# A transposing transfer in place of eight matmuls and a copy for the feature-major operand

### What is the reference?

```python
def layer_norm(x, g, b):
    mu = x.mean(-1, keepdims=True)
    var = jnp.square(x - mu).mean(-1, keepdims=True)
    return (x - mu) * lax.rsqrt(var + LN_EPS) * g + b

def hybrid_mixer(x, ...):
    u = x @ w_in                      # 1024 -> 2568: q, k, v, gates, output gate, pooling
    q, k = silu(causal_conv(u[q, k]))
    h = mlstm_chunkwise(q, k, v, i_pre, f_pre)
    y_m = sigmoid(u[o]) * head_norm(h)
    y_p = multiscale_pool(u[p])
    return concatenate([y_m, y_p]) @ w_out

def reference(x, ...):
    for l in range(4):
        mix = hybrid_mixer(x, ...)
        x = layer_norm(ALPHA * x + mix, ln1_g[l], ln1_b[l])
        x = layer_norm(ALPHA * x + square(relu(x @ w_ff1[l])) @ w_ff2[l], ln2_g[l], ln2_b[l])
    return x
```

### What does the change do?

The steps `tr0`, `tr1` and `tr2` move from TensorE and ScalarE to SP. SP waits for the cast tile and issues one transposing transfer from XH straight to XB. They take no PSUM bank and no unit of TensorE's time in the planner, and whoever reads XB waits for the transfer's semaphore. The planner leaves 18 units instead of 8 between the last transfer of a segment and its first reader, and 10 units instead of 0 between a transfer and the next tile's second half of the norm. The cast of the next tile waits for the transfer before it, because XH is one buffer for each norm.

```diff
-    ready = [(("tr0", 0, s, 3), 8)] if l == 0 else [(("tr2", l - 1, s, 3), 8)]
+    ready = [(("tr0", 0, s, 3), 18)] if l == 0 else [(("tr2", l - 1, s, 3), 18)]
...
-        prev = [(k("tr", c - 1), 0)] if c and not last else []
+        prev = [(k("tr", c - 1), 10)] if c and not last else []
...
-            w.append(Want("tr%d" % which, l, s, c, -1, 2, [(k("lna"), 20)]))
+            w.append(Want("tr%d" % which, l, s, c, -1, 0, [(k("lna"), 20)]))
...
-                    w.append(Want("f1", l, s, (q, j), b, 8, [(("tr1", l, s, 3), 8)]))
+                    w.append(Want("f1", l, s, (q, j), b, 8, [(("tr1", l, s, 3), 18)]))
...  (sp_program)
+                elif kind in ("tr0", "tr1", "tr2"):
+                    w = int(kind[2])
+                    n = g * 4 + i
+                    t = s * 4 + i
+                    q.wait_ge(act_xh[w], n + 1)
+                    e.dma_start_transpose(out=XB[:, :, t * 128:(t + 1) * 128], in_=XH[1 if w == 2 else 0][:, :]).then_inc(xb_landed[w], 16)
...  (pe_program)
-                elif kind in ("tr0", "tr1", "tr2"):
-                    w = int(kind[2])
-                    n = g * 4 + i
-                    ps = bank(banks[0], act_xb[w], n + 1)[:, :].bitcast(BF16).rearrange("p (k t) -> p k t", t=128)
-                    q.wait_ge(act_xh[w], n + 1)
-                    xh = XH[1 if w == 2 else 0]
-                    for k in range(8):
-                        ins = e.transpose(out=ps[:, k, :], in_=xh[:, k * 128:(k + 1) * 128], identity=IDENTB[:, :])
-                    ins.then_inc(full[banks[0][0]], 1)
...
-                    q.wait_ge(act_xb[1], g * 4 + 4)
+                    q.wait_ge(xb_landed[1], 16 * (g * 4 + 4))
...  (act_program)
-                        if n:
-                            pl, ps_ = divmod((n - 1) // 4, 4)
-                            done(q, "tr%d" % w, pl, ps_, (n - 1) % 4)
-                        elif w == 1:
-                            done(q, "tr0", 0, 3, 3)
+                        q.wait_ge(xb_landed[w], 16 * n)
+                        if w == 1:
+                            q.wait_ge(xb_landed[0], 16 * 16)
                         q.wait_ge(dve_ap[w], 2 * n + 2)
                         e.activation(out=XH[w - 1][:, :], in_=XF[:, s * 4 + i, :], func=AF.Identity).then_inc(act_xh[w], 1)
-                elif kind in ("tr0", "tr1", "tr2"):
-                    w = int(kind[2])
-                    t = s * 4 + i
-                    ps = bank(banks[0])[:, :].bitcast(BF16).rearrange("p (k t) -> p k t", t=128)
-                    e.activation(out=XB[:, :, t * 128:(t + 1) * 128], in_=ps, func=AF.Identity).then_inc(act_xb[w], 1)
```

More of the change, by code:

```diff
@@ L101, in k @@
             return (kind + str(which), l, s, i)
-        prev = [(k("tr", c - 1), 0)] if c and not last else []
+        prev = [(k("tr", c - 1), 10)] if c and not last else []
         if which == 0:
             w.append(Want("cast0", l, s, c, -1, 0, prev))
-            w.append(Want("tr0", l, s, c, -1, 2, [(k("cast"), 8)]))
+            w.append(Want("tr0", l, s, c, -1, 0, [(k("cast"), 8)]))
             continue
@@ L181, in take @@
         return bk, uses[bk] - 1
-    n_banks = {"gt2": 2, "oo": 2, "dc": 2, "gt0": 0, "hn": 0, "cast0": 0, "lns1": 0, "lna1": 0, "lns2": 0, "lna2": 0}
+    n_banks = {"gt2": 2, "oo": 2, "dc": 2, "gt0": 0, "hn": 0, "cast0": 0, "lns1": 0, "lna1": 0, "lns2": 0, "lna2": 0, "tr0": 0, "tr1": 0, "tr2": 0}
     while True:
@@ L385, in build @@
         act_xh = {w: sem(f"act_xh{w}") for w in (0, 1, 2)}
-        act_xb = {w: sem(f"act_xb{w}") for w in (0, 1, 2)}
+        xb_landed = {w: sem(f"xb_landed{w}") for w in (0, 1, 2)}
         act_hr = sem("act_hr")
@@ L399, in xb_in @@
             if l == 0:
-                q.wait_ge(act_xb[0], s * 4 + 4)
+                q.wait_ge(xb_landed[0], 16 * (s * 4 + 4))
             else:
-                q.wait_ge(act_xb[2], ((l - 1) * 4 + s) * 4 + 4)
+                q.wait_ge(xb_landed[2], 16 * (((l - 1) * 4 + s) * 4 + 4))
         def done(q, kind, l, s, i):
@@ L767, in act_program @@
                     q.wait_ge(x_landed[s], 16 * 4)
-                    if n:
-                        done(q, "tr0", 0, (n - 1) // 4, (n - 1) % 4)
+                    q.wait_ge(xb_landed[0], 16 * n)
                     e.activation(out=XH[0][:, :], in_=XF[:, n, :], func=AF.Identity).then_inc(act_xh[0], 1)
```

### What did one profiled run look like?

How to read it: one execution, slowest core, us unless ns; L and a number is a source line. 1 busy time by engine, 2 the same in 40 slices (tenths; PEclk the granted TensorE clock), 3 DMA queues, 4 the chain that set the end, 5 groups by cost and what they waited for, 6 DMA issues and landing times.

```text
span 3568.7 us, 48210 instructions; the slowest of 8 cores (3528.3 to 3568.7 us)
## 1 busy us (share of the span) xinstructions
PE 3063.2 (86%) x14858; PEld 1424.9 (40%) x15154; DVE 1697.8 (48%) x3994; ACT 1069.0 (30%) x1744; POOL 778.3 (22%) x1378
## 2 busy tenths in 40 slices
PE   4688789878988889888898988989889888898997
PEld 2333333334443344443343433444334434444443
DVE  1334635453535536355353644446453563536535
ACT  4232323232232423224232332424223232332111
POOL 1331132231131221312222131311313113131000
PEclk8889978989999999999999999999989999999998
DMA  9466877756666446545454554645546445544653
GB/s 191 56 93 94 119 104 92 101 83 91 84 80 87 72 71 86 82 71 84 71 84 71 95 84 60 97 71 88 83 67 95 72 72 83 83 73 76 112 77 77
DMA packets 283504, 306.31 MB, mean 86 GB/s; under 512 B 12120, under 2 KB 274936, under 8 KB 283256
## 3 DMA queue, kind: packets, MB, share of 16 engines
q0 software_dynamic: 272512, 269.04, 53.2%
q1 hardware_dynamic: 10744, 34.17, 3.2%
HBM read 563.56 MB, written 8.65 MB: 160 GB/s over the span
## 4 chain that ended last, share of the span: by engine, by line
PE 68%; DVE 12%; issue 7%; DMA 5%; ACT 5%; POOL 1%; DVEq 1%; ACTq 0%; SPq 0%; POOLq 0%
PE PS L741 21%; PE PS L750 20%; PE PS L637 10%; PE PS L724 5%; PE PS L679 5%; PE PS L667 3%; DMA MR<-w_in 3%; ACT HN L866 2%; DMA LNB<-ln_b 2%; DVE XF L1080 2%; DVE XF L1083 1%; PE PS L733 1%; ACT H L879 1%; DVE WS L957 1%; DVE YM L1040 1%
## 5 line engine op out<-in xcount | busy, mean ns | idle before, releaser
L750 PE MATMUL PS<-FR,H 128*128 128x512 bf16 x3994 | 962.4, 390 | 21.4 <-DVE XF L1102 7.2
L741 PE MATMUL PS<-XB,FR 128*128 128x512 bf16 x4011 | 967.3, 391 | 15.2 <-DMA FR<-w_ff 6.8
L750 PEld LDWEIGHTS PS<-FR,H 128*128 128x128 bf16 x4096 | 406.3, 100 | 514.6 <-issue 82.9
L741 PEld LDWEIGHTS PS<-XB,FR 128*128 128x128 bf16 x4096 | 406.4, 101 | 502.6 <-issue 78.0
L1089 DVE TENSOR_TENSOR H<-H 128x512 bf16<-128x512 bf16 x512 | 220.0, 430 | 686.7 <-ACT H L879 683.4
L637 PE MATMUL PS<-XB,MR 128*128 128x512 bf16 x2000 | 506.7, 397 | 30.7 <-DMA MR<-w_in 24.9
L879 ACT ACTIVATE H<-PS 128x512 bf16<-128x512 f32 x512 | 298.7, 595 | 762.6 <-PE PS L741 760.3
L1102 DVE TENSOR_TENSOR XF<-XF,PS 128x512 f32<-128x512 f32 x384 | 259.3, 685 | 241.4 <-PE PS L750 238.3
L493 POOL TENSOR_SCALAR DG<-IDENTB,WCVT 128x128 bf16<-128x128 bf16 x512 | 323.0, 645 | 0.0
L637 PEld LDWEIGHTS PS<-XB,MR 128*128 128x128 bf16 x2048 | 205.2, 101 | 282.7 <-issue 84.0
L781 ACT ACTIVATE XH<-XF 128x1024 bf16<-128x1024 f32 x112 | 118.3, 1057 | 571.3 <-DVE XF L1083 571.3
(11 more groups left out here) (124 smaller groups left out, 2656.3 us busy)
## 6 DMA issues: line engine op xcount, KB each, us to landing
FR<-w_ff POOLq DMA_DIRECT2D x144, 1024.0 KB, 11.4
MR<-w_in POOLq DMA_DIRECT2D x80, 1024.0 KB, 10.9
MR<-w_out POOLq DMA_DIRECT2D x32, 1024.0 KB, 9.7
XF<-x SPq DMA_DIRECT2D x16, 512.0 KB, 15.0
LNG<-ln_g SPq DMA_DIRECT2D x16, 512.0 KB, 7.4
LNB<-ln_b SPq DMA_DIRECT2D x16, 512.0 KB, 9.0
y<-XF SPq DMA_DIRECT2D x16, 512.0 KB, 2.7
WP<-w_pool POOLq DMA_DIRECT2D x4, 128.0 KB, 8.2
```

Of the source, the lines that this page charges most:

```text
L741: ins = e.matmul(ps[:, :], lhsT=W[:, k, (j % 4) * 128:(j % 4 + 1) * 128], rhs=XB[:, k, tok], start=k == 0, stop=k == 7)
L750: ins = e.matmul(ps[:, :], lhsT=H[:, j, p:p + 128], rhs=W[:, j, :], start=j == 0, stop=j == 7)
```

### How fast was the old version?

| | |
|---|---|
| measured time, median of 3 | 3566.6 us (3557.1 to 3641.0) |
| the profiled execution | 3570.1 us |
| its span, the slowest core (the cores: 3528.3 to 3568.7) | 3568.7 us |
| TensorE busy | 3063.2 us, 86% |
| VectorE busy | 1697.8 us, 48% |
| ScalarE busy | 1069.0 us, 30% |
| GpSimd busy | 778.3 us, 22% |
| chain that ended last | TensorE 68%, VectorE 12%, issue 7%, DMA 5%, ScalarE 5% |
| DMA moved | 306.31 MB, mean 86 GB/s |
| copy PSUM to XB on ScalarE | 128 times, median 1023 ns |
| mean granted TensorE clock, slowest core | 0.924 (others 0.929 to 0.935) |

### What did the forecast say?

It took TensorE, busy 86% of the span, as the bound; 70 us of matmul time and some 60 us of waits gained, 45 and about 40 us given back, left -45 us: 3520 us, range 3440 to 3680.

### Faster or slower?

Change in run time: +2.1%.

The changed kernel is slower: ratio of its times to those of before 1.0213, 95% interval 1.0152 to 1.0274. The profiled execution took 3639.1 us, with a span of 3637.7 us on the slowest core (3610.6 to 3637.7). So some 70 to 76 us were lost. The granted clock was 0.925 to 0.931, with a median of 0.928 on each die, against 0.933 and 0.932 before. Half a per cent of TensorE's some 3000 us of work is about 15 us, an estimate, so the clock can carry only a small part of the loss by itself.

A forecast was written before the change was run, and what follows sets the result against it.

The forecast's parts named there:

- Matmuls and stops taken off TensorE: TensorE's in-order queue: without transposing matmuls and the stops ahead of them, 70 us of matmul time and some 60 us of waits gained.
- ScalarE and landing waits: ScalarE's in-order casts wait for the previous transfer from the single buffer, and readers for landings: about 40 us given back.
- its own worst case: Transfers of 10 us or more hold ScalarE, TensorE's banks stay full: 256 us lost against 130 gained, about 3690 us.
- The input part stays for the most part.: Of TensorE's 29.0 us of stops for input tiles, most stays, since the first products still need that operand.
- Row loads ahead of a transfer: SP's queue: 1 MB of scale and bias ahead of a segment's last transfer, 15 x 8 us, 45 us given back.
- Landing of 4 to 7 us: Each 256 KB transposing transfer on SP's queue estimated at 4 to 7 us, instead of about 2 us for matmuls and copy.

### Why was the prediction wrong?

It said 3520 us, a gain of about 45 us; the kernel took 3636.4 to 3639.1 us and lost some 70 to 76 us. That lies inside the range it gave, 3440 to 3680 us, but on the other side of the time before.

**The main cause of the outcome is the cast's wait for the previous transfer.** Each cast waits in ScalarE's in-order queue until the transfer before it has landed, since the cast buffer of each norm is single. In the changed kernel 283.4 us of ScalarE's idle time ended with such a landing, in 38 waits of up to 15.8 us, and its idle time ahead of the casts rose by 165.2 us. With the two existing buffers used in turn, and no other edit, the layers took 3148.2 us instead of 3266.9 us in the median of the eight cores, 118.7 us less (128.8 us on the slowest cores), and the whole kernel went from 1.0213 of the time before to 0.9867 (0.9817 to 0.9917). The same edit made to the kernel before left its time where it was (0.9994, 0.9966 to 1.0022): there the buffer's readers are eight matmuls, and buffer and bank are free again in about 2 us. The second cause is the start: the first product began some 53 us later, and that alone takes back more than half of what the layers gain without the hold.

One such wait in the timeline of the changed kernel (start us, us, engine, line, operation, idle before it):

```profile
1608.69 7.07 PE L738 MATMUL PS<-XB,FR 128*128 128x512 bf16 x32
...
1610.68 0.60 ACT L868 ACTIVATE H<-PS 128x512 bf16<-128x512 f32 x1 [1.13 <-PE PS L738]
...
1613.11 1.29 DVE L1072 SCALAR_TENSOR_TENSOR XF<-XF,LRS,LNB 128x1024 f32<-128x1024 f32 x1
1619.22 1.06 ACT L775 ACTIVATE XH<-XF 128x1024 bf16<-128x1024 f32 x1 [7.94 <-DMA XB<-XH]
1620.19 1.55 ACT L868 ACTIVATE H<-PS 128x512 bf16<-128x512 f32 x3
...
1620.91 4.42 PE L738 MATMUL PS<-XB,FR 128*128 128x512 bf16 x10 [5.14 <-ACT H L868]
```

The normed tile is ready at 1614.4 us; the cast starts at 1619.2 us, when the previous tile has landed. The cast of the tile before had ended at 1606.4 us, so that transfer took some 12.8 us. Behind the waiting cast three ReLUs stand in the queue with their PSUM banks full; the MLP has just three banks, so TensorE stops for 5.14 us. Its next 10 matmuls take 4.42 us, where 32 took 7.07 us ahead of the stop. ScalarE is busy 26% of the span and lies far from being the bottleneck, yet its place in the order sets when banks come free.

**The steps, one by one.**

- *Matmuls and stops taken off TensorE, 130 us together.* Right in kind; the size was not measured by itself. With the hold gone the layers run 93.2 us shorter than before in the median of the cores (111.1 us on the slowest), and this is net of what the transfers still cost there.
- *ScalarE and landing waits, 40 us given back.* This is the step that failed. The wait was named, its price was guessed. It measured 118.7 us (128.8 us on the slowest cores), 1.1 us for each of the 112 casts of normed tiles. The prediction kept its own worst case, 2 us lost per tile and 256 us in all, for a side branch that needs transfers of 10 us or more; but a median of 4.4 us with a tail up to 15.7 us in the layers was enough. The price should have been worked out from how far ScalarE may fall behind: three MLP banks, each filled in about 1.8 us (32 matmuls in 7.07 us).
- *"The input part stays for the most part."* The second step that failed: it put the start's waits as kept and no loss, and the start lost 52.6 us (54.4 us on the slowest cores). Before, the first product started at 29.6 us; with the operand made by transfers it started at 82.4 us, after a first transfer of 32.7 us. With the input tiles alone put back on TensorE the start came back, and the kernel took 1.0116 of the time before. Moving 7 MB of loads to the other queue left the first product at 82.6 us, and using two cast buffers at 82.1 us; both edits together, with the norm rows on the other queue too, brought it to 69.6 us. So the order within SP's queue and the hold explain some 13 us of it together. That the rest is the transfers' competition with the loads is likely, since the DMA engines were busy 97% of the time between 30 and 90 us, but no run shows it.
- *Row loads ahead of a transfer, 45 us given back.* Not found. With the rows on another queue the landings in the layers had a median of 4.3 us and a longest of 16.5 us (4.5 and 15.9 us with the same loads moved but the rows in SP's queue), and the time changed by less than its interval. That it cost nothing was luck for the forecast: the 45 us that it put in too much hid a part of what it left out elsewhere.
- *Landing of 4 to 7 us.* Right at the median, 4.4 us; it is the tail that held ScalarE, up to 15.8 us.

The account up to the first output store, in the median of the eight cores: 52.6 us lost at the start, 93.2 us that the layers gain once the hold is gone, 118.7 us that the hold costs them; together 78.1 us lost (72.1 us on the slowest cores, from 54.4, 111.1 and 128.8). The last two are differences to one and the same run, the changed kernel with its two buffers used in turn, so the sum comes out by construction; it shows the sizes, not that nothing else is in them. The small drop of the clock is inside them. That the long transfers are long because the weight stream shares the DMA engines is likely, but no run took the weight stream away, and it stays open.

The Trainium skill ("Advanced Engine Details and Errata", section "X-Bar Transpose (TRN2)") says that transposing transfers on this chip are as fast as regular ones. The trace does not agree where like is compared with like: the hardware queues moved 33.57 MB more than before (67.74 less 34.17 MB) for 6.6% of the engines' span more, about 139 GB/s, while their ordinary transfers in the kernel before moved 34.17 MB in 3.2%, about 300 GB/s. The weight stream, which reads float32 and writes bf16 (563.56 MB read from HBM in all), wrote 269.04 MB in 50.9%, about 145 GB/s. So the measured rate of the transposing transfers is about half that of ordinary ones on their own queue, and the measurement decides here.

### What carries over to other kernels?

When work moves from an engine to a transfer, look first at the buffer that the transfer reads: it is held from issue to landing, 3 to 16 us here instead of 2 us, and whoever refills it in an in-order queue passes that time to everything behind it. Give it a second buffer in the same edit; here the two that existed only had to be used in turn, and a change that lost 2% became a gain of 1.3%. And look at the start by itself: here a stage that ran on TensorE beside the first loads took some 53 us longer as transfers among them.

### What did the runs show of the hardware?

- A transposing transfer of 256 KB took 3.0 us at least from issue to landing, 4.4 us at the median, and 32.7 us for the first one among the loads of the start, of which 20.9 us went by in its issue (1.2 us at the median). It came as small packets: 135,168 packets more than before for 128 transfers, 1056 each, all of them under 512 B (147,288 such packets instead of 12,120).
- A second queue brought next to no bandwidth: with 7 MB moved to ScalarE's queue the core moved 265 GB/s instead of 248 in the first 30 us and 138 instead of 147 in the 60 us behind them, 16.24 MB in 90 us both times. The parameters on SP's queue, issued at the same place, landed at 22.9 us instead of 12.4 us.
- A stop of TensorE costs more than its length. The 32 matmuls of 512 columns ahead of the stop of 5.14 us took 7.07 us, 221 ns each, at the upper of the two clock levels (2.4 GHz); the 10 behind it took 4.42 us, 442 ns each, at the lower one (1.2 GHz), so some 2.2 us more went by. The profile's granted clock was 1.00 in the 7.2 us ahead of the stop and 0.50 in the 4.4 us behind it. Over the whole span the cores were granted 0.925 to 0.931 with these stops, and 0.933 to 0.938 with the two cast buffers used in turn.
